# Query side of a latent attention: factor chains of all token tiles merged, rank product and queries as three fp32r products

## The edit

- The rank product and the queries become split products. ACT rounds `w_dq` and both halves of `w_uq` (`q_high`) and the scaled residual (`hbTp[0]`); DVE subtracts for `w_dq` (`q_low`) and for the residual (`hbTp[1]`); POOL subtracts for both halves of `w_uq`. The latents are split on DVE behind their gain (`cqg`, `cqTp`).
- The three `rstd` chains of the keys become one over six columns that waits for all three tiles' squares, and the three of the latents one over three columns.
- The transposed key weights and `w_uv` are loaded when the rank product is done, both halves of `w_o` when the queries are done, since the split parts lie where these were loaded earlier.

```diff
-        hbT = area(82.5, KC, NTOK)
-        cqT = area(56.5, 3, NTOK)
+        cqTp = (area(56.5, 3, NTOK, r=True), area(90.5, 3, NTOK, r=True))
+        cqg = area(94.25, 3, NTOK)
+        hbTp = (area(82.5, KC, NTOK, r=True), area(40, KC, NTOK, r=True))
...
+        def q_parts(n):
+
+            _, k, c = items[n]
+            return (area((0, W_KB, 24, W_KB + 64)[n], k, c, r=True), area(W_KB + IT_SLOT[n] * 16, k, c, r=True))
...
                     sp.dma_start(wuk[:, :, :], rows_of(w_uk, 0, 2)).then_inc(s_uk, 16)
+                    sp.wait_ge(w_used, 2)
                     sp.dma_start(wukT[:, :, :], w_ukT).then_inc(s_mla, 16)
                     sp.dma_start(wuv[:, :, :], rows_of(w_uv, 0, 2)).then_inc(s_mla, 16)
-                if n == len(items) - 1:
+                if n == IT_WO:
                     sp.wait_ge(w_used, IT_UQ + 2)
...
+            for n in (IT_UQ, IT_UQ + 1):
+                pool.wait_ge(aw_hi, n)
+                nc.gpsimd.tensor_tensor(q_parts(n)[1], weights(n), q_parts(n)[0].bitcast(f32), SUB).then_inc(uq_lo, 1)
             pool.wait_ge(c_new, 3)
...
             columns_high(2, hT, G_KV)
+
+            def q_high(n):
+                await_item(act, n)
+                A(q_parts(n)[0], weights(n), ACT.Copy).then_inc(aw_hi, 1)
+
+            q_high(IT_DQ)
+            for n in range(KC):
+                A(hbTp[0][:, n, :], xT[:, n, :], ACT.Copy, scale=G[:, G_B + n:G_B + n + 1]).then_inc(n_hi, 1)
             act.wait_ge(rms_ready, 2)
...
+            q_high(IT_UQ)
+            q_high(IT_UQ + 1)
             act.wait_ge(ntr, 8 + 6)
...
+            sum_squares(2)
+            q_low(IT_DQ)
             for n in range(KC):
-                TS(hbT[:, n, :], xT[:, n, :], G[:, G_B + n:G_B + n + 1], None, MUL).then_inc(n_lo, 1)
-            sum_squares(2)
+                dve.wait_ge(n_hi, 24 + n + 1)
+                STT(hbTp[1][:, n, :], xT[:, n, :], G[:, G_B + n:G_B + n + 1], hbTp[0][:, n, :].bitcast(f32), MUL, SUB)\
+                    .then_inc(n_lo, 1)
             rms(2, 4)
...
+            dve.wait_ge(ckr_sq, 3)
+            rstd(st[:, RCK:RCK + 6], st[:, SCK:SCK + 6])
+            rck = st[:, RCK:RCK + 6].rearrange("p (t c) -> p t c", t=3)
+            link(TT(rck, rck, st[:, RSTD:RSTD + NT].unsqueeze(2).to_broadcast([P, NT, 2]), MUL))
             for t in range(NT):
...
-                dve.wait_ge(ckr_sq, t + 1)
-                rstd(st[R, RCK + 2 * t:RCK + 2 * t + 2], st[R, SCK + 2 * t:SCK + 2 * t + 2])
...
+            dve.wait_ge(dq_sq, 3)
+            rstd(st[:, RQL:RQL + NT], st[:, SQL:SQL + NT])
+            link(TT(st[:, RQL:RQL + NT], st[:, RQL:RQL + NT], st[:, RSTD:RSTD + NT], MUL))
             for t in range(NT):
                 R = slice(0, ROWS[t])
-                dve.wait_ge(dq_sq, t + 1)
-                rstd(st[R, RQL + t:RQL + t + 1], st[R, SQL + t:SQL + t + 1])
-                link(TT(st[R, RQL + t:RQL + t + 1], st[R, RQL + t:RQL + t + 1], st[R, RSTD + t:RSTD + t + 1], MUL))
                 TS(cqs[R, t, :], mla_bank(None, "dq", t)[R, 0:384], st[R, RQL + t:RQL + t + 1], None, MUL)\
                     .then_inc(cq_scaled, 1)
...
+                TT(cqg[:, :, tok(t)], src, gain(G_QL, 3, ROWS[t]), MUL).then_inc(chain, 1)
+                count[0] = count[0] + 1
+            dve.wait_ge(chain, count[0])
+            link(CP(cqTp[0], cqg))
+            TT(cqTp[1], cqg, cqTp[0].bitcast(f32), SUB).then_inc(cqT_done, 3)
...
+            pe.wait_ge(aw_lo, 1)
+            for t in range(NT):
+                b = mla_bank(pe, "dq", t)
+                for k in range(KC):
+                    if t == 0:
+                        pe.wait_ge(n_lo, 16 + k + 1)
+                    i = products(b[0:ROWS[t], 0:Q_RANK], [x[:, k, tok(t)] for x in hbTp],
+                                 [x[:, k, :] for x in q_parts(IT_DQ)], k == 0, k == KC - 1)
+                i.then_inc(dq_mm, 1)
...
             pe.wait_ge(cqT_done, 3)
-            await_item(pe, IT_UQ)
-            await_item(pe, IT_UQ + 1)
+            pe.wait_ge(uq_lo, 2)
             for o in range(12):
...
-                    i = mm(b[0:ROWS[t], 0:384], cqT[:, k, tok(t)], weights(IT_UQ + n // 2)[:, k, n % 2 * 384:(n % 2 + 1) * 384],
-                           start=(k == 0), stop=(k == 2))
+                    i = products(b[0:ROWS[t], 0:384], [x[:, k, tok(t)] for x in cqTp],
+                                 [x[:, k, n % 2 * 384:(n % 2 + 1) * 384] for x in q_parts(IT_UQ + n // 2)], k == 0, k == 2)
```

More of the change, by code:

```diff
@@ L245, in yoco_step @@
              "oT_prompt_mm", "oT_prompt", "oT_sample_mm", "oT_sample", "wo_mm"))
-        wuk_hi, wuk_lo, pg_lo = (sem(n) for n in ("w_uk_high", "w_uk_split", "page_split"))
+        aw_hi, aw_lo, pg_lo = (sem(n) for n in ("attention_weights_high", "attention_weights_split", "page_split"))
         pg_first = [sem("first_pages_ready0"), sem("first_pages_ready1")]
@@ L683, in _ @@
             act.wait_ge(w_used, IT_UQ + 1)
-            A(wukp[0], wuk, ACT.Copy).then_inc(wuk_hi, 1)
+            A(wukp[0], wuk, ACT.Copy).then_inc(aw_hi, 1)
             for h in range(N_HEADS):
@@ L1048, in _, with q_low @@
             dve.wait_ge(x_new, 24)
+            def q_low(n):
+                dve.wait_ge(aw_hi, n)
+                TT(q_parts(n)[1], weights(n), q_parts(n)[0].bitcast(f32), SUB).then_inc(aw_lo, 1)
+            sum_squares(2)
+            q_low(IT_DQ)
             for n in range(KC):
-                TS(hbT[:, n, :], xT[:, n, :], G[:, G_B + n:G_B + n + 1], None, MUL).then_inc(n_lo, 1)
-            sum_squares(2)
+                dve.wait_ge(n_hi, 24 + n + 1)
+                STT(hbTp[1][:, n, :], xT[:, n, :], G[:, G_B + n:G_B + n + 1], hbTp[0][:, n, :].bitcast(f32), MUL, SUB)\
+                    .then_inc(n_lo, 1)
             rms(2, 4)
@@ L1091, in _ @@
                 dve.wait_ge(cq_tr, t + 1)
-                TT(cqT[:, :, tok(t)], mla_bank(None, "cqT", t)[:, 0:384].rearrange("p (k q) -> p k q", k=3)[:, :, 0:ROWS[t]],
-                   gain(G_QL, 3, ROWS[t]), MUL).then_inc(cqT_done, 1)
+                src = mla_bank(None, "cqT", t)[:, 0:384].rearrange("p (k q) -> p k q", k=3)[:, :, 0:ROWS[t]]
+                TT(cqg[:, :, tok(t)], src, gain(G_QL, 3, ROWS[t]), MUL).then_inc(chain, 1)
[3 more added lines that the diff above has]
+            TT(cqTp[1], cqg, cqTp[0].bitcast(f32), SUB).then_inc(cqT_done, 3)
             sqnr = st[:, SQN:SQN + 48].rearrange("p (t c h) -> p t c h", t=3, c=2)
@@ L1130, in _ @@
                 .then_inc(qa_dve, 1)
[L1133 to L1134 removed]
+            dve.wait_ge(aw_hi, 4)
+            TT(wukp[1], wuk, wukp[0].bitcast(f32), SUB).then_inc(aw_lo, 1)
             dve.wait_ge(rb_done, 4)
@@ L1623, in _ @@
             column_units(D_DN, FF_BL, lambda c: [x[:, c, :] for x in ffTp], ff_lo, dout_mm, ff_done)
-            for name, it, w, src, done in (("ckr", IT_CK, 320, hT, ckr_mm), ("dq", IT_DQ, Q_RANK, hbT, dq_mm)):
-                await_item(pe, it)
-                for t in range(NT):
-                    b = mla_bank(pe, name, t)
-                    for k in range(KC):
-                        if t == 0:
-                            pe.wait_ge(n_hi if it == IT_CK else n_lo, 16 + k + 1)
-                        i = mm(b[0:ROWS[t], 0:w], src[:, k, tok(t)], weights(it)[:, k, :], start=(k == 0), stop=(k == KC - 1))
-                    i.then_inc(done, 1)
-                if it == IT_CK:
-                    statistics(4)
-                pe.wait_ge(done, 3)
-                pe.sem_inc(w_used, 1)
+            await_item(pe, IT_CK)
+            for t in range(NT):
+                b = mla_bank(pe, "ckr", t)
+                for k in range(KC):
+                    if t == 0:
+                        pe.wait_ge(n_hi, 16 + k + 1)
+                    i = mm(b[0:ROWS[t], 0:320], hT[:, k, tok(t)], weights(IT_CK)[:, k, :], start=(k == 0), stop=(k == KC - 1))
+                i.then_inc(ckr_mm, 1)
+            statistics(4)
+            pe.wait_ge(ckr_mm, 3)
+            pe.sem_inc(w_used, 1)
+            pe.wait_ge(aw_lo, 1)
+            for t in range(NT):
+                b = mla_bank(pe, "dq", t)
+                for k in range(KC):
+                    if t == 0:
+                        pe.wait_ge(n_lo, 16 + k + 1)
+                    i = products(b[0:ROWS[t], 0:Q_RANK], [x[:, k, tok(t)] for x in hbTp],
+                                 [x[:, k, :] for x in q_parts(IT_DQ)], k == 0, k == KC - 1)
+                i.then_inc(dq_mm, 1)
+            pe.wait_ge(dq_mm, 3)
+            pe.sem_inc(w_used, 1)
             pe.wait_ge(rms_ready, 2)
```

17 lines of the change are left out of this document (6 added, 11 removed).

## The computation

```python
def mla_mixer(x, pos, c, kr, r, kpos, ...):
    h = rmsnorm(x, norm_g)
    cq = rmsnorm(h @ w_dq, q_lat_g)                  # rank product: 1024 -> 384
    q = jnp.einsum('bsr,rhd->bshd', cq, w_uq)        # queries: 384 -> 8 x 192
    qn = rmsnorm(q[..., :D_NOPE], qn_g)
    qr = rope(rmsnorm(q[..., D_NOPE:], qr_g), pos)
    ...
def shared_key_side(x, pos, kv_norm_g, w_dkv, kv_lat_g, w_kr, kr_g):
    h = rmsnorm(x, kv_norm_g)
    c = rmsnorm(h @ w_dkv, kv_lat_g)
    kr = rope(rmsnorm(h @ w_kr, kr_g), pos)
    return c, kr
```

## Where the time went without the edit

| | |
|---|---|
| median of 3 runs | 1861.03 us (1860.92 to 1863.53) |
| profiled execution | 1863.72 us, its span 1862.0 us |
| busy in the span | PE 95%, DVE 68%, ACT 51%, POOL 4% |
| TensorE clock, mean | 0.974 of full speed |

### Its profile

The page is one execution under the profiler, slowest core; times in us unless marked ns, Lnnn a source line. Parts: engine busy times, 40 slices in busy tenths (PEclk is TensorE's granted clock), DMA queues, the critical chain, the costliest instruction groups (busy, mean ns, idle before and its releaser), DMA issues.

```text
span 1862.0 us, 24844 instructions
## 1 busy us (share of the span) xinstructions
PE 1763.3 (95%) x8832; PEld 1439.5 (77%) x8832; DVE 1258.6 (68%) x1704; ACT 953.9 (51%) x1196; POOL 74.7 (4%) x141
## 2 busy tenths in 40 slices
PE   6999999999988899999987799999999999999997
PEld 4698989999746777777754688888888888888885
DVE  5466365552467455655514888989898989898895
ACT  4343243332234444444403467676777767676863
POOL 0000000000001112112000000000000000000000
PEclk8999999999999999999978899999999999999999
DMA  8342434333512101001002489898889989898983
GB/s 296 115 145 70 157 124 145 139 136 119 198 70 104 29 19 40 28 28 39 18 12 113 181 323 379 323 351 338 334 347 334 356 324 359 328 366 314 376 323 123
DMA packets 71468, 368.90 MB, mean 198 GB/s; under 512 B 8240, under 2 KB 18752, under 8 KB 34336
## 3 DMA queue, kind: packets, MB, share of 16 engines
q1 hardware_dynamic: 64256, 351.82, 50.6%
q0 software_dynamic: 5408, 11.43, 2.1%
q10 hardware_dynamic: 1728, 4.63, 0.7%
HBM read 365.61 MB, written 2.24 MB: 198 GB/s over the span
## 4 chain that ended last, share of the span: by engine, by line
PE 82%; DVE 10%; issue 4%; ACT 3%; DMA 0%; DVEq 0%; ACTq 0%; SPq 0%
PE bank L1478 22%; PE bank L1480 21%; PE bank L1479 21%; PE bank L1518 3%; PE bank L1773 2%; PE bank L1658 1%; PE bank L1868 1%; PE bank L1886 1%; PE bank L1894 1%; DVE sks L1179 1%; ACT at_r L797 1%; PE bank L1633 1%; ACT at L742 1%; PE bank L1676 1%; PE bank L1590 1%
## 5 line engine op out<-in xcount | busy, mean ns | idle before, releaser
L1478 PE MATMUL bank<-at_r,at_r 128*128 128x512 f32 (+2 forms) x1968 | 720.7, 366 | 23.5 <-PE bank L1480 9.3
L1480 PE MATMUL bank<-at_r,at_r 128*128 128x512 f32 (+2 forms) x1968 | 708.0, 360 | 0.0
L1479 PE MATMUL bank<-at_r,at_r 128*128 128x512 f32 (+2 forms) x1968 | 707.5, 360 | 0.0
L1257 DVE TENSOR_TENSOR at_r<-at,at_r 128x2048 fp32r<-128x2048 f32 x264 | 597.0, 2289 | 73.1 <-ACT at_r L797 69.2
L797 ACT ACTIVATE at_r<-at 128x2048 fp32r<-128x2048 f32 x264 | 495.9, 1912 | 1.6 <-PE bank L1480 1.5
L1478 PEld LDWEIGHTS bank<-at_r,at_r 128*128 128x128 f32 (+1 forms) x1968 | 368.9, 187 | 81.6 <-issue 17.0
L1480 PEld LDWEIGHTS bank<-at_r,at_r 128*128 128x128 f32 (+1 forms) x1968 | 368.8, 187 | 51.2
L1479 PEld LDWEIGHTS bank<-at_r,at_r 128*128 128x128 f32 (+1 forms) x1968 | 369.8, 188 | 46.8
L904 DVE TENSOR_TENSOR at_r<-at,at_r 128x2048 fp32r<-128x2048 f32 x57 | 130.4, 2289 | 106.7 <-ACT at_r L554 106.6
L554 ACT ACTIVATE at_r<-at 128x2048 fp32r<-128x2048 f32 x57 | 108.9, 1913 | 135.4 <-PE bank L1480 96.1
L1179 DVE TENSOR_REDUCE sks<-at 128x8 f32<-128x1024 f32 x64 | 77.9, 1216 | 84.7 <-ACT at L742 84.7
(11 more groups left out here) (307 smaller groups left out, 1563.6 us busy)
## 6 DMA issues: line engine op xcount, KB each, us to landing
at<-in_m_un SPq DMA_DIRECT2D x264, 1024.0 KB, 4.9
at<-in_d_gu SPq DMA_DIRECT2D x22, 1024.0 KB, 4.9
at<-in_w_in SPq DMA_DIRECT2D x16, 1024.0 KB, 6.0
at<-in_d_down SPq DMA_DIRECT2D x11, 1024.0 KB, 5.0
at<-in_w_out SPq DMA_DIRECT2D x8, 1024.0 KB, 4.9
at<-in_c_lat POOLq DMA_DIRECT2D x64, 128.0 KB, 2.3
at<-in_w_o SPq DMA_DIRECT2D x2, 2048.0 KB, 15.2
at<-in_w_uq SPq DMA_DIRECT2D x2, 1152.0 KB, 10.6
```

Source lines behind the costliest of these rows:

```text
L1257: TT(low_part[raw_slot[q]], raw[raw_slot[q]], high_part[hi_slot[q]].bitcast(f32), SUB).then_inc(u_lo, 1)
L1478: mm(out, xh, wh, start=first, stop=False)
L1479: mm(out, xh, wl, start=False, stop=False)
L1480: return mm(out, xl, wh, start=False, stop=last)
```

## On the chip

Run time stayed within half a per cent, up by 0.34%.

The changed kernel takes 1867.49 us (median of 9 runs, 1865.88 to 1872.34); the kernel before takes 1862.10 in the same comparison (9 runs, 1859.73 to 1863.53). The ratio is 1.0034, with a 95% interval of 1.0023 to 1.0044: slower by 4.3 to 8.2 us, with 5.4 between the medians. The forecast was 1867.1; it was carried from the median of three runs of the kernel before, 1861.0, which is 1.1 lower than the median here.

What follows compares the result with a forecast made beforehand. The bound was taken to be the moment tile 0's queries are ready for DVE, which then works three tiles without a gap. PE's start 7.8 us later less 1.7 gained gave +6.1 on 1861.0: 1867.1, range 1858.3 to 1870.5.

Steps and rivals of the forecast that it cites:

- The forecast's case: Before the queries: POOL's reading subtractions hold DVE's latent chain until POOL is done; +6.1 us, 1867.1, chance 0.50.
- Front work: Ahead of the latents' chain: splitting delays the norm's statistics from 499.22 to 502.3; merged chains and faster rank product follow.
- POOL's subtraction: Query weights' low parts on POOL: one pass per input, 4.3 us per half, from 514.8 to 523.3.
- The hold: DVE's latent chain stands from 514.8 to 523.3 beside POOL, then finishes its last 1.0 us at 524.3.
- The tail: Latents' scaling, transposes, residual copies, evacuation, rounding and subtraction between latent chain and queries: 7.3 us.
- Tile 0's queries: First query tile on PE: split products take 6.29 instead of 7.95 us, 1.7 gained, with the same 2.2 of low clock.
- No hold: Rival: POOL runs beside DVE without holding it, DVE's steps keep their 0.2 us; -2.2 us, 1858.8, chance 0.33.
- DVE ahead of POOL: Rival: latent chain ends before 514.8, only the latents' rounding and subtraction wait for POOL; -0.3 us, 1860.7, chance 0.10.
- The clock going too: Rival: PE is granted full clock at the queries' start and POOL holds nothing; -4.4 us, 1856.6, chance 0.07.

Runs made afterwards that it cites:

- e1: Changed kernel with the query weights' low parts subtracted on DVE, none on POOL, and ACT rounding both halves earlier; 1857.8 us, ratio 0.9980 to the kernel before.
- e3: e1 plus two POOL subtractions of an SBUF tile from itself, from the rotation's end, that nobody waits for before the queries are done; 1867.4 us, ratio 1.0037.
- e8: Changed kernel with only the first half's subtraction left on POOL, the second on DVE behind the latents' low parts; 1865.0 us, ratio 1.0017 to the kernel before.
- e5: Changed kernel with ACT rounding the query weights directly behind the residual's high columns, so POOL subtracts earlier; 1870.3 us, ratio 1.0047 to the kernel before.
- e4: e1 plus five POOL fills with zeros of a 2304-wide area, from the rotation's end, reading no tile; 1860.3 us, ratio 1.0000 to the kernel before.
- e6: e3 with POOL's two reading subtractions begun when the first latent tile is scaled, not at the rotation's end; 1862.0 us, ratio 1.0009 to the kernel before.
- e9: e4 with POOL's five fills begun when the first latent tile is scaled, not at the rotation's end; 1860.4 us, ratio 0.9993 to the kernel before.

## Looking back

### Why the prediction was right, step by step

The forecast's case is the one that came, and its mechanism is shown: e1 takes POOL's subtractions away and the loss goes; e3 adds such work for nobody and the loss returns; e8 halves it; e5 moves it. All times here are behind the first key product, forecast first.

- *Front work*: statistics at 17.2, found at 16.5; rank product's end at 26.6 (12.6 us of products), found at 26.7; latents' chain from 28.4, found 27.8. Right to within 0.7.
- *POOL's subtraction*: 4.3 us each, found 5.0. This term was mis-sized. I took one pass per input of the fill's rate; the fill itself takes 2.06 for 2304 columns (e4), so a subtraction costs 2.4 fills. The estimate of 5.1 from the Trainium skill's figure for 2048 columns (GPSIMD Engine Reference, section 3.1) was nearer, and the trace agrees with it.
- *The hold*: DVE back at 39.2, found at 39.8. POOL's extra 1.4 comes on top, and part of it is given back: DVE's chain had three steps left when POOL began, and two of them ended with POOL's subtractions, so only 0.26 us of the chain followed POOL's end, not 1.0. The Trainium skill (SBUF — State Buffer, section "Who interferes with whom") puts it as a rule: two SBUF inputs on DVE and a reading GpSimd instruction exclude each other for a whole instruction, a GpSimd instruction that only writes leaves such a step alone. The rows agree with both halves (5.04 beside a read, 0.16 beside a fill).
- *The tail*: 7.3 us from the first scaling to the queries, found 7.8. The waits are the ones forecast (residual copies 3.0, last latent transpose), but the transposes in it ran at low clock: the last four of the residual took 1.06, for which I had 0.5.
- *Tile 0's queries*: 1.7 gained, found 12.4 - 11.3 = 1.1 from first product to DVE's first sum. The first 18 products took 5.9 us at the low clock, for which 3.1 are due at 0.174 each: 2.8 us lost, where I had kept the 2.2 of before.

Stage: +7.9 found against +6.1. The 1.8 between them are POOL's duration (+1.4), the tail (+0.5) and tile 0 (+0.6), less 0.7 at the chain. The medians differ by 5.4, with an interval up to 8.2. So the forecast's 1867.1 meets the measured 1867.5 partly by luck: the stage cost more than its terms said, the medians show less than that one profile, and the median of the kernel before was 1.1 higher than the one that the forecast started from. Why the medians show less stays open.

The rivals. *No hold* decided at the point that the prediction named: DVE's steps did not keep their 0.2 us. Its price is what e1 comes nearest to, 1857.8 (forecast 1858.8). *DVE ahead of POOL* was close: the chain fell three steps, 0.6 us, short of it. That the rounding would then have waited, as that case had it, e6 shows (4.00 for 0.66). *The clock going too* did not come. The windows of the changed kernel, answering to the earlier trace rows, have the granted clock behind the busy times:

```profile
515.00:520.00 5.00, 0.00 (x0) 0.00 (x0) 4.97 (x2) 0.00 (x0) 5.00 (x2) 0.53 0.15 61
...
530.00:535.00 5.00, 5.00 (x16) 5.00 (x17) 0.00 (x0) 0.49 (x1) 0.00 (x0) 0.50 0.00 0
535.00:540.00 5.00, 5.00 (x28) 5.00 (x28) 0.00 (x0) 1.89 (x4) 0.00 (x0) 0.93 0.02 3
```

While DVE is held PE has nothing, the clock falls to 1.2 GHz, and it comes back only 6 us into the queries.

### What to carry to other kernels

Price an instruction given to an otherwise idle POOL by what DVE does beside it. If it reads SBUF tiles, the first DVE step with two SBUF operands that comes beside it waits for its end, however short that step is (0.16 us became 5.04), and a rounding from SBUF to SBUF waited too (0.66 became 4.00). Steps that read PSUM kept their time. Here 5.1 us on DVE, put where DVE waited anyway, were 9.7 us better than 10 us on POOL. And when a chain of waits is shortened, look first for what else ends there: merging four chains away alone moved nothing, because DVE then waited 5.14 us for the rank product's last tile.

### What the runs showed of the hardware that was not expected

- A fill on POOL holds DVE's rounding from SBUF to SBUF (128x960 cast: 0.66 alone, 2.20 beside fills in e9; 4.00 beside a read in e6), and in the one case seen a 128x3 scaling (2.08 in e4, 0.17 alone), but not DVE's two-operand steps. I had counted only operands. The Trainium skill (SBUF — State Buffer, section "Who interferes with whom") covers it: it says that copies, casts and scalings can run in a 2-port mode, and that such an instruction and GpSimd block each other. The runs agree for the cast and for that one scaling.
- The hold seems to go both ways: the five fills, 10.32 in e4, took 10.71 in e9, where the cast ran between them, and the two subtractions 10.63 in e5, beside 320-wide steps, where they took 10.03 in the changed kernel.
- A subtraction on POOL took 4.07 with one tile as both inputs (e3, e6) and 5.0 with two tiles (changed kernel, e8). No run here tells why.
